# Moving the evictions of gate and query tiles behind the next tile's first chunk

### Which function is being tuned?

```python
h = rms_norm(x, norm_mix) * (1.0 + sc_a) + sh_a
z = h @ w_in
q, k, v, rq, rf, ri, rg, ga, gr = jnp.split(z, ...)
o_attn = sink_attention(q, k, v, ...)              # window 128, 16 query heads, 4 kv heads
sig = jax.nn.sigmoid(rf)
logf = jnp.log(lbh + (1.0 - lbh) * sig)
kr = (1.0 - lbh) * (1.0 - sig)
qr = jax.nn.silu(rq) * REC_DK ** -0.5
o_rec, s_new = hgrn2_chunked(qr, kr, ri, logf, s0) # 8 heads, 128 x 128 state each
o_rec = rms_norm(o_rec, hgrn_norm) * jax.nn.silu(rg)
mixed = jax.nn.sigmoid(ga) * o_attn + jax.nn.sigmoid(gr) * o_rec
x = x + g_a * (mixed @ w_out)
h2 = rms_norm(x, norm_mlp) * (1.0 + sc_m) + sh_m
x = x + g_m * (jnp.square(jax.nn.relu(h2 @ w_up)) @ w_down)
```

### What does the change do?

The evictions of the tiles of kind `rf`, `rq`, `ga`, `gr` and `rg`, except those of the unit `rg` 3, are held: they are yielded after the first chunk of the next tile and the steps planned for that chunk. The two merge steps of an `rg` tile move from chunks 0 and 2 of the next tile to chunks 1 and 3. The products on TensorE keep their order.

```diff
+LATER = ("rf", "rq", "ga", "gr", "rg")
...
+    held = None
...
-            if merging and c in (0, 2):
+            if merging and c in (1, 3):
                 yield ("merge", merging, c // 2)
-                merging = None if c else merging
+                merging = None if c == 3 else merging
...
             yield from plan.get((x.t, c), [])
+            if held:
+                yield ("evac", held)
+                held = None
             if scanning is not None and c < 3:
...
-        yield ("evac", x)
+        if x.kind in LATER and (x.kind, x.i) != ("rg", 3):
+            held = x
+        else:
+            yield ("evac", x)
```

### Where does the old version spend its time?

How to read it: one execution, slowest core, us unless ns; L and a number is a source line. 1 busy time by engine, 2 the same in 40 slices (tenths; PEclk the granted TensorE clock), 3 DMA queues, 4 the chain that set the end, 5 groups by cost and what they waited for, 6 DMA issues and landing times.

```text
span 1185.2 us, 21987 instructions
## 1 busy us (share of the span) xinstructions
PE 1123.6 (95%) x8805; PEld 1059.3 (89%) x8805; DVE 703.2 (59%) x1440; ACT 536.1 (45%) x951; POOL 172.4 (15%) x137
## 2 busy tenths in 40 slices
PE   5898999998999989999999999899999999999997
PEld 4797889876899978989989999699999999999997
DVE  5735555445487767477788554736464555537465
ACT  3433556465546664755555423543323232232324
POOL 1400000000132213213121001321101010010101
PEclk9899999988999989999999999899999999999998
DMA  9884333212322311221322373032322322322202
GB/s 309 268 291 139 109 106 107 74 37 71 116 90 75 109 54 61 69 84 63 110 64 73 100 251 113 2 108 72 105 74 72 107 72 72 97 81 72 73 35 81
DMA packets 108922, 120.53 MB, mean 102 GB/s; under 512 B 2708, under 2 KB 98796, under 8 KB 108533
## 3 DMA queue, kind: packets, MB, share of 16 engines
q1 hardware_dynamic: 108821, 119.13, 31.1%
HBM read 109.29 MB, written 11.80 MB: 102 GB/s over the span
## 4 chain that ended last, share of the span: by engine, by line
PE 45%; DVE 3%; ACT 1%; issue 1%; POOL 0%; DVEq 0%; ACTq 0%; POOLq 0%
PE PS L860 41%; PE PS L833 1%; DVE wR L1448 1%; PE PS L983 0%; PE PS L773 0%; PE PS L782 0%; DVE tmp L1432 0%; PE PS L1055 0%; PE PS L806 0%; POOL hR L1767 0%; ACT wR L1116 0%; DVE xhat L1416 0%; DVE xT L1465 0%; PE PS L1022 0%; ACT hR L1185 0%
## 5 line engine op out<-in xcount | busy, mean ns | idle before, releaser
L860 PE MATMUL PS<-hR,wR 128*128 128x288 f32 x3744 | 528.4, 299 | 1.9 <-DVE mods L1476 1.0
L860 PEld LDWEIGHTS PS<-hR,wR 128*128 128x128 f32 x3744 | 505.6, 189 | 11.6 <-issue 9.6
L1448 DVE TENSOR_TENSOR wR<-raw,wR 128x512 fp32r<-128x512 f32 x260 | 213.6, 821 | 84.5 <-ACT wR L1116 77.2
L860 PE MATMUL PS<-actR,wR 128*128 128x288 f32 (+2 forms) x1920 | 260.9, 297 | 1.8 <-DVE actR L1596 1.8
L860 PEld LDWEIGHTS PS<-actR,wR 128*128 128x128 f32 x1920 | 257.0, 189 | 3.0 <-DVE actR L1596 2.0
L1116 ACT ACTIVATE wR<-raw 128x512 fp32r<-128x512 f32 x260 | 164.3, 632 | 141.6 <-PE PS L860 132.9
L1782 POOL TENSOR_TENSOR D<-b 128x512 f32<-128x512 f32 (+1 forms) x48 | 59.5, 1239 | 484.6 <-PE PS L948 264.2
L1809 POOL TENSOR_TENSOR actR<-tmp,actR 128x576 fp32r<-128x576 f32 x32 | 46.3, 1448 | 304.7 <-DVE actR L1511 304.7
L1511 DVE CAST actR<-tmp 128x576 fp32r<-128x576 f32 x32 | 15.2, 476 | 125.7 <-ACT tmp L1227 125.7
L815 PE MATMUL PS<-wR,hR 128*128 128x256 f32 x600 | 78.9, 288 | 0.0
L815 PEld LDWEIGHTS PS<-wR,hR 128*128 128x128 f32 x600 | 74.4, 193 | 2.1 <-issue 1.7
(11 more groups left out here) (227 smaller groups left out, 1189.4 us busy)
## 6 DMA issues: line engine op xcount, KB each, us to landing
raw<-in_w_in SPq DMA_DIRECT2D x30, 1024.0 KB, 5.1
raw<-in_w_up SPq DMA_DIRECT2D x16, 1024.0 KB, 5.5
raw<-in_w_down SPq DMA_DIRECT2D x16, 1024.0 KB, 4.9
mid<-in_w_ada SPq DMA_DIRECT2D x12, 1024.0 KB, 5.0
ada<-in_w_ada SPq DMA_DIRECT2D x8, 1024.0 KB, 11.9
S<-in_state_hgrn SPq DMA_DIRECT2D x8, 512.0 KB, 4.4
out_hgrn_sample<-S SPq DMA_DIRECT2D x8, 512.0 KB, 4.9
raw<-in_w_out SPq DMA_DIRECT2D x4, 1024.0 KB, 5.1
```

Of the source, the lines that this page charges most:

```text
L860: mm = pe.matmul(PS[:, 2 * x.pair + h, 0:size], weights(x, w, k, col), rhs[r], start=(k == 0 and n == 0), stop=(k == last and n == 2))
L1448: done(dve.tensor_tensor(w[:, 1, cols], raw[SLOT[SPLITS[n]]][:, cols], w[:, 0, cols].bitcast(F32), ALU.subtract), s_lo)
```

### What were the times without the change?

| | |
|---|---|
| time, median of 3 runs | 1181.65 us (1181.28 to 1184.76) |
| the profiled execution's own span | 1185.2 us |
| TensorE busy | 1123.6 us, 95% |
| VectorE busy | 703.2 us, 59% |
| ScalarE busy | 536.1 us, 45% |
| GpSimd busy | 172.4 us, 15% |

### Faster or slower?

New time over old: 1.0147, so slower.

The changed kernel takes 1198.59 us (median of 4 runs, 1197.43 to 1203.27) against 1181.55 us for the kernel before on the same occasion: 17.0 us slower, a ratio of 1.0147 with a 95% interval of 1.0124 to 1.0170. The forecast was 1178.2 us with a range up to 1186.0.

The account below looks back on a forecast made before the run. TensorE was taken to bound the stretch, so only its waits count: 5.5 us less at levels and matrix plus 1 us at scores, minus 3 us for later banks, gives 3.5 us less, 1178.2 us, range 1171.5 to 1186.0.

Parts of the forecast that it names:

- What bounds the stretch: First HGRN gate tile to up projection: TensorE bounds, busy 190.77 of 200 us between 330 and 530; only its waits matter.
- What the later banks cost: Banks come free later: 0.5 us at each of four modulation products, 1 us over four places at value tiles; 3 us back.
- What the change wins: TensorE's waits: 5.5 us off level products (7.8) and attention matrix (3.2), 1 us off scores; 6.5 us less.
- the quoted tile: One gate tile: ScalarE stood 4.47 us before it, then table load 1.28 and eviction 0.65 us; VectorE another 2.37 us.
- The way to the other side: Four modulation products each wait about 2 us for an eviction (+8 us), levels gain only 3 us: near 1186.5 us.
- The clock: Granted TensorE clock, 0.91 between 250 and 330 us, would enlarge a gain or a loss; no size given.

### Why was the prediction wrong?

The prediction said faster by 3.5 us, within 1171.5 to 1186.0; the kernel became 17.0 us slower, 1198.59 us.

- **What bounds the stretch: right.** It said that only TensorE's waits can be won or lost. Both kernels run the same 8805 matmuls and load ScalarE's tables 44 times; TensorE's waits between 180 and 660 us went from 21.0 to 31.9 us.
- **What the later banks cost: the step that failed.** It charged 0.5 us for each of four modulation products, 2 us, and 1 us for the value tiles. The modulation products went from 1.6 to 11.2 us of waiting, 9.6 us, and the value tiles from none to 5.5 us: 15.1 us where 3 were charged. The places and the mechanism were named (though it is the second short value tile that reuses the query tile's banks, not the first); the size was guessed instead of laid out. The chain could be added up from the kernel before. At the gate tile that is evicted at 267.65 us in the kernel before, only a table load of 1.28 us stood between the exponentials (an attention step's work on ScalarE) and the eviction, and TensorE came to the modulation product 1.9 us after the eviction's end. The change puts ahead of the eviction a split quarter on ScalarE and on VectorE (0.63 and 0.69 us), a reciprocal and a scaling (0.17 and 0.74), two score maxima (0.43 and 0.42), and the next two exponentials with the reads of their sums (1.24 together). With the load that is 5.6 us; in the changed kernel it took 6.0 us, from 266.07 to 272.08. TensorE has only one chunk of 1.8 us between the eviction's new place in the order and the modulation product, and it waited 4.03 us there.
- **What the change wins: also wrong, though less of the miss.** It let ScalarE begin the next chunk's steps instead of standing for the tile's last product, and expected 5.5 us less waiting of the level products and the attention matrix and 1 us less of the scores. Two things did not come. First, ScalarE still stands: its waits for a tile's last product went from 24.4 to 17.3 us, as 15.5 us now stand at the split that comes next and waits for the same product. Nor did VectorE stand another 2.37 us at the quoted tile: it waited for that same eviction. Second, TensorE's waits for levels, matrix and scores fell by 4.6 us (16.8 to 12.2) only while the new bank waits stood, as the table below shows. With the eight costly evictions put back, the other 30 left the sum at 16.8 us; with only those eight held, it fell to 12.1. The places agree: the kernel before waits 1.7 us for scores between 282 and 310 us and 2.0 us for levels between 452 and 465 us, and the changed kernel waits 3.3 and 4.7 us for banks there instead. So the 4.6 us are mostly waiting under another name, and a gain of 6.5 us was not there.
- **The way to the other side: the right one, too small.** It gave 2 us for each modulation product and 1186.5 us. They cost 2.4 us each, but it left out the value tiles and set no price on the clock, and it kept 3 us of gain on the levels.
- **The clock: named, not priced.** After the 4.03 us wait the granted clock was 0.52 for 10.1 us, and TensorE did 53 matmuls where the kernel with the evictions ahead of the steps did 68. An estimate of the whole comes from the mean clock: 0.976 in the kernel before (span 1185.2 us), 0.974 in the change (1195.7) and 0.980 with the evictions ahead (1179.6) leave 28.4, 31.1 and 23.6 us of full-speed time ungranted. Against the kernel before that is 2.7 us, and with 10.9 us more waiting 13.6 of the 14.5 us that this stretch lost. Against the kernel with the evictions ahead it is 7.5 us, and with 10.1 us more waiting (31.9 less 21.8) 17.6 us for 16.1 us between the spans. These are single executions and clocks rounded to 0.001, so the clock's share is known only as some 3 to 8 us.

The waits of TensorE between 180 and 660 us, in us:

| kernel | levels | matrix | scores | sum of the three | modulation products | value tiles |
|---|---|---|---|---|---|---|
| kernel before | 7.8 | 3.2 | 5.8 | 16.8 | 1.6 | 0 |
| changed kernel | 5.3 | 3.6 | 3.3 | 12.2 | 11.2 | 5.5 |
| change, four before a modulation product put back | 5.3 | 3.6 | 6.6 | 15.5 | 1.6 | 5.7 |
| change, four before a value tile put back | 7.3 | 3.6 | 3.3 | 14.2 | 12.4 | 0 |
| change, all eight put back | 7.3 | 3.6 | 5.9 | 16.8 | 1.6 | 0 |
| only the eight held | 5.7 | 3.1 | 3.3 | 12.1 | 12.8 | 5.5 |
| all 38 held, ahead of the steps | 8.1 | 3.1 | 5.8 | 17.0 | 1.6 | 0.6 |

The main cause is thus shown: a held eviction stands on ScalarE and VectorE behind the attention and HGRN steps of the chunk, which wait for other engines, while the next product on TensorE needs its banks. With the same 38 evictions held, but placed ahead of those steps, the kernel stood at 0.9992 of the kernel before (0.9978 to 1.0005), where the change stood at 1.0147. Eight evictions carry most of it. Put back to their own tile's end, they left 1.0037; held alone in the kernel before, they gave 1.0110. Of these, the four before a modulation product are worth 7.3 us when put back alone. The four before a short value tile gave nothing that could be measured when put back alone (1.0137), and 5.7 us when the other four were back as well; 3.2 of the 5.5 us that the value tiles no longer waited came back at the levels and the modulation products, and why they did stays open. With all 38 held and the modulation product one chunk later, its own wait fell from 11.2 to 4.0 us, but the next tile then waited 6.5 us for the same banks, and the kernel took 1200.17 us, a ratio of 1.0114, where 1.006 to 1.010 was expected. Open too is how the last 0.37% divides between the other 30 evictions and the moved merge steps; the merge steps moved in the kernel at 0.9992 as well, so they do not have to cost anything.

### What carries over to other kernels?

Where one order serves all engines, moving an eviction later is safe only as far as the next use of its banks, counted by that product's place in TensorE's order; short tiles and inserted products come first, and must be looked at one by one. If an eviction is to move, put it ahead of the steps that wait for other engines, not behind them; here that avoided the loss and won nothing, 0.9992. Before an operation is moved because its engine stands idle at it, look at what the next one in the order waits for: at one gate tile ScalarE stood 4.47 us before the eviction, and without it 4.52 us before the split behind it. And a wait that shrinks is a gain only if no new one stands close ahead of it.

### What did the runs show of the hardware?

- In the changed kernel the clock stayed down longer than the wait that preceded it: 0.52 for 10.1 us behind a wait of 4.03 us, 0.53 for 6.5 us behind one of 4.73 us.
- A change of table cost ScalarE little more than the load itself: the read of the exponentials' sum ended at 270.77 (270.58 and 0.19), the load took 270.79 to 272.07, and the sigmoid began at 272.08, together 1.31 us. The Trainium skill, "ScalarE: Activation LUTs", section "What ACT_TABLE_LOAD costs", gives about 1283 ns for the load, with which the trace agrees, and about 2.66 us in all with a drain; here the trace shows no such drain, and the measurement decides.
